# A two-layer encoder trunk on eight cores: weights stored by blocks, V kept position-major in DRAM, denominator columns set in SBUF

## The diff under test

The host passes `w_in` in two arrays: `w_blk`, in which each block of 512 columns lies so that the part of one partition (8 pieces of 512 values) is contiguous, and `w_head`, in which the key, query and gate columns of one head lie likewise (8 pieces of 384 values). A head's weights come with one transfer instead of three, into a view of the ring's slot that is 384 columns wide. `wsT` is laid out in the same manner. V is kept in DRAM as `v_d[position, pair, 256]`, so that a store writes two pairs, 1,024 bytes of each position; its loads fetch 512 bytes for each position, into columns 2 to 257 of the 260 in `vn` and `v16`. The constant 2.0 is no longer set in the staging buffers and stored with V: GpSimd sets the columns beside V in `vn` and `v16` at the start of each head stage, and TensorE waits for that before its first matmul with V.

```diff
@@ -18,6 +18,8 @@
 EPS = 1e-6
 SCALE = 128 ** -0.5
 C_U, C_V, C_ZA, C_Q, C_K, C_VB, C_ZB, C_GA, C_GB = 0, 2048, 4096, 6144, 7168, 8192, 9216, 10240, 11264
+
+BLOCKS = ("V0", "V1", "GA0", "GA1", "GB0", "GB1", "VV0", "VV1", "VV2", "VV3", "U0", "U1", "U2", "U3", "Z0", "Z1", "Z2", "Z3")
 LAYERS = ((0, 4096, 3072), (1, 3072, 2048))
 NEAR_GROUPS = ((3, 3, 3, 3, 3, 3, 3, 3), (3, 3, 3, 3, 2, 2))
 HEADS = 8
@@ -517,15 +519,10 @@
     if w.prev is not None:
         bank, full = w.prev.last
         pool.wait_ge(k.s[f"full{bank}"], full)
-    dst = k.ring[w.slot]
     if name[0] == "H":
-        h = int(name[1:])
-        for i, c in enumerate((C_K, C_Q, C_ZB)):
-            src = k.w_in[l, :, c + h * 128:c + h * 128 + 128].rearrange("(kc k) c -> k kc c", k=128)
-            pool.dma_start(out=dst[:, :, 128 * i:128 * i + 128], in_=src).then_inc(k.s[f"w_in{w.slot}"], 16)
-        return
-    base = {"V": C_VB, "GA": C_GA, "GB": C_GB, "VV": C_V, "U": C_U, "Z": C_ZA}[name[:-1]] + 512 * int(name[-1])
-    src = k.w_in[l, :, base:base + 512].rearrange("(kc k) c -> k kc c", k=128)
+        dst, src = k.ring_h[w.slot], k.w_head[l, int(name[1:])].rearrange("p (kc c) -> p kc c", c=384)
+    else:
+        dst, src = k.ring[w.slot], k.w_blk[l, BLOCKS.index(name)].rearrange("p (kc c) -> p kc c", c=512)
     pool.dma_start(out=dst[:], in_=src).then_inc(k.s[f"w_in{w.slot}"], 16)
 
 
@@ -549,8 +546,9 @@
 def project(pe, k, q, acc, lo, hi):
 
     hT, t0 = rows(k, q.t, 512)
+    w = k.ring_h[q.w.slot] if q.kind in ("k", "q", "zb") else k.ring[q.w.slot]
     for kc in range(lo, hi):
-        i = pe.matmul(acc, lhsT=k.ring[q.w.slot][:, kc, q.col:q.col + 128], rhs=hT[:, kc, t0:t0 + 512],
+        i = pe.matmul(acc, lhsT=w[:, kc, q.col:q.col + 128], rhs=hT[:, kc, t0:t0 + 512],
                       start=(kc == 0), stop=(kc == 7))
     return i
 
@@ -582,7 +580,6 @@
     s, nT = k.s, ntW // 128
     v_d = k.scr[li]["v"]
     xn0 = led0["xn_done"]
-    sq0, hT0, full_ost0 = led0["sq_done"], led0["hT_done"], led0["ost_full"]
 
     def sp_program():
         def load_x(j):
@@ -592,7 +589,7 @@
 
         def load_v(bb):
 
-            src = k.w_in[l, :, C_VB + 512 * bb:C_VB + 512 * bb + 512].rearrange("(kc k) c -> k kc c", k=128)
+            src = k.w_blk[l, BLOCKS.index(f"V{bb}")].rearrange("p (kc c) -> p kc c", c=512)
             for i in range(4):
                 sp.dma_start(out=k.vraw[bb][:, 2 * i:2 * i + 2, :], in_=src[:, 2 * i:2 * i + 2, :]).then_inc(s[f"vraw_in{4 * bb + i}"], 16)
 
@@ -612,8 +609,8 @@
                 continue
             o = q.ost
             sp.wait_ge(s["ost_full"], o + 1)
-            sp.dma_start(out=v_d[q.c * 2:q.c * 2 + 2, q.t * 128:(q.t + 1) * 128, :].rearrange("h p e -> p h e"),
-                         in_=k.ost[o % NOST][:, 0:520].rearrange("p (h e) -> p h e", e=260)).then_inc(s[k.led.stores[o][0]], 16)
+            sp.dma_start(out=v_d[q.t * 128:(q.t + 1) * 128, q.c * 2:q.c * 2 + 2, :],
+                         in_=k.ost[o % NOST][:, 0:512].rearrange("p (h e) -> p h e", e=256)).then_inc(s[k.led.stores[o][0]], 16)
             if li == 0 and q.c == 1 and q.t + 6 < nT:
                 load_x(q.t + 6)
 
@@ -636,10 +633,8 @@
             if kind != "group":
                 continue
             o = q.ost
-            act.wait_ge(s["ones_done"], 2 * NOST * (li + 1))
             staging_free(act, k, o)
-            act.activation(out=k.ost[o % NOST][:, 0:520].rearrange("p (h e) -> p h e", e=260)[:, :, 2:258],
-                           in_=k.ps[:, q.bank, :].rearrange("p (h e) -> p h e", e=256), func=AF.Copy)._wait_ge(
+            act.activation(out=k.ost[o % NOST][:, 0:512], in_=k.ps[:, q.bank, :], func=AF.Copy)._wait_ge(
                 s[f"full{q.bank}"], q.full).then_inc(s["ost_full"], 1)
             if li == 0 and q.c == 1 and q.t + 5 < nT:
                 squares(q.t + 5)
@@ -709,11 +704,6 @@
         if li == 0:
             pool.dma_start(out=k.ident[:], in_=k.ident_d[:, :]).then_inc(s["ident_in"], 16)
             pool.memset(k.neghalf[:], -0.5).then_inc(s["const_done"], 1)
-        else:
-            stores_until(pool, k, full_ost0 - 1)
-        for i in range(NOST):
-            for e in (0, 258):
-                pool.memset(k.ost[i][:, 0:520].rearrange("p (h e) -> p h e", e=260)[:, :, e:e + 2], 2.0).then_inc(s["ones_done"], 1)
         if li == 0:
             for i in range(4):
                 pool.wait_ge(s[f"vraw_in{4 + i}"], 16)
@@ -779,16 +769,16 @@
             if pair:
                 u = v_user(2 * pair - 1, c)
                 sp.wait_ge(s[f"full{u.obank}"], u.ofull)
-            sp.dma_start(out=k.vn[:, 8 * c:8 * c + 8, :],
-                         in_=v_d[pair][1024 * c:1024 * c + 1024, :].rearrange("(j p) e -> p j e", p=128)).then_inc(s[f"vn_in{c}"], 16)
+            sp.dma_start(out=k.vn[:, 8 * c:8 * c + 8, 2:258],
+                         in_=v_d[1024 * c:1024 * c + 1024, pair, :].rearrange("(j p) e -> p j e", p=128)).then_inc(s[f"vn_in{c}"], 16)
 
         def load_v16(pair):
             if pair:
                 u = info["far"][2 * pair - 1][-1]
                 sp.wait_ge(s[f"full{u.obank}"], u.ofull)
             for kb, t0 in ((0, 0), (1, k16_1)):
-                sp.dma_start(out=k.v16[:, kb, :, :], in_=v_d[pair][t0:t0 + 2048, :].rearrange("(s r) e -> s r e", r=16)).then_inc(
-                    s["v16_in"], 16)
+                sp.dma_start(out=k.v16[:, kb, :, 2:258],
+                             in_=v_d[t0:t0 + 2048, pair, :].rearrange("(s r) e -> s r e", r=16)).then_inc(s["v16_in"], 16)
 
         stores_until(sp, k, v_last)
         for i, n in enumerate(x_stores):
@@ -984,6 +974,8 @@
             elif e[0] == "pv":
                 u = e[1]
                 pt, ps = k.pt[u.n % 4], k.ps[:, u.obank, :]
+                if u.n == units[0].n:
+                    pe.wait_ge(s["ones_done"], 4 * (li + 1))
                 pair = u.head // 2
                 if u.kind == "near":
                     for c in sorted({j // 8 for j, _, _ in u.pieces[0]}):
@@ -1043,6 +1035,10 @@
         for i, n in enumerate(x_stores):
             if n:
                 pool.wait_ge(s[f"x_out{i}"], n)
+
+        for c in (1, 258):
+            pool.memset(k.vn[:, :, c:c + 1], 2.0).then_inc(s["ones_done"], 1)
+            pool.memset(k.v16[:, :, :, c:c + 1], 2.0).then_inc(s["ones_done"], 1)
         if li:
             pool.wait_ge(s["bias_done"], 16)
         pool.dma_start(out=k.perm[:], in_=k.perm_d[:, :]).then_inc(s["perm_in"], 16)
@@ -1292,7 +1288,7 @@
         pool.wait_ge(s[f"full{head_end['pe'][0]}"], head_end["pe"][1])
         pool.memset(k.ones[:], 1.0).then_inc(s["const_done"], 1)
         weight("GB1")
-        pool.dma_start(out=k.wsT[:], in_=k.wsT_d[l].rearrange("g q p -> q g p")).then_inc(s["wsT_in"], 16)
+        pool.dma_start(out=k.wsT[:], in_=k.wsT_d[l].rearrange("q (g p) -> q g p", g=16)).then_inc(s["wsT_in"], 16)
         names = ["VV3", "VV2", "VV0", "VV1", "U0", "Z0", "U1", "Z1", "U2", "Z2", "U3", "Z3"]
         lasts = {}
         for e in ev:
@@ -1540,11 +1536,12 @@
     dt = nc.dram_tensor
     k = Kernel()
     x_in = dt("x", [4096, D], F32, kind="ExternalInput").ap()
-    k.w_in = dt("w_in", [2, D, NIN], F32, kind="ExternalInput").ap()
+    k.w_blk = dt("w_blk", [2, len(BLOCKS), 128, 4096], F32, kind="ExternalInput").ap()
+    k.w_head = dt("w_head", [2, HEADS, 128, 3072], F32, kind="ExternalInput").ap()
     k.w_pa = dt("w_pa", [2, DA, D], F32, kind="ExternalInput").ap()
     k.w_pb = dt("w_pb", [2, D, D], F32, kind="ExternalInput").ap()
     k.w_o = dt("w_o", [2, D, D], F32, kind="ExternalInput").ap()
-    k.wsT_d = dt("wsT", [2, 16, 128, 128], F32, kind="ExternalInput").ap()
+    k.wsT_d = dt("wsT", [2, 128, 2048], F32, kind="ExternalInput").ap()
     k.bs_d = dt("bs", [2, 2048], F32, kind="ExternalInput").ap()
     k.gpre_d = dt("g_pre", [2, D], F32, kind="ExternalInput").ap()
     k.gpost_d = dt("g_post", [2, D], F32, kind="ExternalInput").ap()
@@ -1557,7 +1554,7 @@
     out_d = dt("out", [2048, D], F32, kind="ExternalOutput").ap()
     k.scr = []
     for li, (l, ntW, ntF) in enumerate(LAYERS):
-        d = {"v": dt(f"v_d{li}", [4, ntW, 260], BF16).ap(), "o16": dt(f"o16_d{li}", [2, ntF, 129], F32).ap(),
+        d = {"v": dt(f"v_d{li}", [ntW, 4, 256], BF16).ap(), "o16": dt(f"o16_d{li}", [2, ntF, 129], F32).ap(),
              "yb": dt(f"yb_d{li}", [8, 128, ntF], BF16).ap(), "g": dt(f"g_d{li}", [16, 128, ntF], BF16).ap(),
              "s": dt(f"s_d{li}", [16, 128, ntF], BF16).ap(), "a": dt(f"a_d{li}", [16, 128, ntF], BF16).ap(),
              "xo": dt("xmid", [ntF, D], F32).ap() if li == 0 else out_d}
@@ -1569,6 +1566,7 @@
     k.hT = at("hT", [128, 8, 3072], BF16, O_HT)
     k.hTb = at("hTb", [128, 8, 1024], BF16, O_HX)
     k.ring = [at(f"ring{i}", [128, 8, 512], BF16, O_RING + 8192 * i) for i in range(4)]
+    k.ring_h = [at(f"ring_h{i}", [128, 8, 384], BF16, O_RING + 8192 * i) for i in range(3)]
```

(23 more changed lines are left out.)

## What the kernel has to compute

```python
def hybrid_layer(x, ...):                       # two of them, one after the other
    h = rms_norm(x, g_pre)
    proj = h @ w_in                             # [1024] @ [1024, 12288]
    u_a, v_a, z_a, q_b, k_b, v_b, z_b, gate_a, gate_b = split(proj)
    y_a = spatial_gating(gelu(u_a), gelu(v_a), ln_g, ln_b, w_s, b_s) * silu(z_a)
    # 8 heads of 128; (window, dilation) = (128,1), (512,4), (2048,16), centred, ALiBi,
    # combined by their softmax denominators
    y_b = mixture_of_dilations(q_b, k_b, v_b) * silu(z_b)
    m = sigmoid(gate_a + b) * (y_a @ w_pa) + sigmoid(gate_b + b) * (y_b @ w_pb)
    return x + rms_norm(m @ w_out, g_post)
```

## The kernel as it stood

| what | value |
|---|---|
| median of 3 runs | 2,881.53 us (2,881.09 to 2,885.07) |
| profiled execution, its own time | 2,887.78 us |
| its span (slowest core, core 1) | 2,886.2 us |
| spans of the eight cores | 2,858.7 to 2,886.2 us |
| granted TensorE clock, mean by core | 0.984 to 0.987 |
| TensorE matmul busy | 2,696.9 us (93%) |
| VectorE / ScalarE / GpSimd busy | 1,280.7 (44%) / 1,092.9 (38%) / 322.5 us (11%) |
| DMA queue of SyncE / of GpSimd, share of 16 engines | 34.4% / 21.1% |
| DMA packets; under 512 bytes | 414,684; 79,872 |
| chain that ended last | TensorE 75%, DMA 15%, VectorE 4%, ScalarE 3% |

### Profiler output for the unedited kernel

How to read it: one execution, slowest core, us unless ns; L and a number is a source line. 1 busy time by engine, 2 the same in 40 slices (tenths; PEclk the granted TensorE clock), 3 DMA queues, 4 the chain that set the end, 5 groups by cost and what they waited for, 6 DMA issues and landing times.

```text
span 2886.2 us, 51388 instructions; the slowest of 8 cores (2858.7 to 2886.2 us)
## 1 busy us (share of the span) xinstructions
PE 2696.9 (93%) x17384; PEld 1538.8 (53%) x17384; DVE 1280.7 (44%) x2741; ACT 1092.9 (38%) x1949; POOL 322.5 (11%) x392
## 2 busy tenths in 40 slices
PE   5579999998999999999999998999999998999998
PEld 2234555555445544444687773455554454445776
DVE  3232666666248732222455551066563574122343
ACT  3344666665332334343212122455554333442011
POOL 1000112111001100000112121011110010000122
PEclk9899999999999999999999999999999999999999
DMA  7875445643722455463665648646657255684553
GB/s 177 123 130 103 111 109 141 143 109 100 155 51 72 99 143 123 113 151 119 159 178 156 177 133 87 124 113 134 152 124 156 55 105 135 130 185 139 159 158 122
DMA packets 414684, 371.81 MB, mean 129 GB/s; under 512 B 79872, under 2 KB 369920, under 8 KB 412128
## 3 DMA queue, kind: packets, MB, share of 16 engines
q1 hardware_dynamic: 304048, 268.59, 34.4%
q0 software_dynamic: 110384, 99.93, 21.1%
HBM read 311.26 MB, written 127.77 MB: 152 GB/s over the span
## 4 chain that ended last, share of the span: by engine, by line
PE 75%; DMA 15%; DVE 4%; ACT 3%; issue 2%; SPq 1%; POOL 0%; ACTq 0%; DVEq 0%; POOLq 0%
PE ps L553 40%; PE ps L1472 10%; PE ps L1264 8%; PE ps L1460 5%; PE ps L1484 5%; DMA x<-x 4%; DMA v_d<-ost 3%; PE ps L1005 3%; PE ps L971 3%; DMA s_d<-ost 2%; DMA o_d<-stg 2%; DMA g_d<-ost 1%; PE ps L1255 1%; DVE stg L916 1%; ACT ost L641 1%
## 5 line engine op out<-in xcount | busy, mean ns | idle before, releaser
L553 PE MATMUL ps<-hT,ring 128*128 128x512 bf16 x5888 | 1378.4, 381 | 16.9 <-ACT tz L1161 9.9
L553 PEld LDWEIGHTS ps<-hT,ring 128*128 128x128 bf16 x5888 | 566.5, 98 | 602.8 <-issue 30.0
L845 ACT ACTIVATE et<-ps 128x512 bf16<-128x512 f32 (+2 forms) x600 | 319.8, 535 | 270.5 <-PE ps L971 186.0
L1472 PE MATMUL ps<-at,wpa 128*128 128x256 bf16 x2560 | 294.7, 274 | 6.4 <-DMA at<-a_d 6.4
L1264 PE MATMUL ps<-ring,hT 128*128 128x512 bf16 x1280 | 292.2, 379 | 2.8 <-DMA ring<-w_in 2.7
L1472 PEld LDWEIGHTS ps<-at,wpa 128*128 128x128 bf16 x2560 | 251.4, 98 | 37.0 <-issue 6.9
L704 PE MATMUL ps<-ring,hT 128*128 128x512 bf16 x768 | 187.2, 403 | 68.6 <-DVE hT L669 57.6
L1234 DVE TENSOR_TENSOR ost<-ub,zt 128x512 bf16<-128x512 bf16 x160 | 68.1, 425 | 390.2 <-ACT zt L1176 332.2
L1399 ACT ACTIVATE junk<-ps 128x1024 bf16<-128x1024 f32 x40 | 41.0, 1025 | 458.5 <-PE ps L1484 458.5
L894 DVE TENSOR_TENSOR pt<-et,mk 128x512 bf16<-128x512 bf16 (+2 forms) x336 | 130.8, 394 | 173.1 <-ACT et L845 171.9
L1264 PEld LDWEIGHTS ps<-ring,hT 128*128 128x128 bf16 x1280 | 121.0, 98 | 132.4 <-issue 4.5
(11 more groups left out here) (102 smaller groups left out, 2613.7 us busy)
## 6 DMA issues: line engine op xcount, KB each, us to landing
ring<-w_in POOLq DMA_DIRECT2D x34, 1024.0 KB, 12.7
x<-x SPq DMA_DIRECT2D x56, 512.0 KB, 7.2
g_d<-ost SPq DMA_DIRECT2D x160, 128.0 KB, 2.2
s_d<-ost SPq DMA_DIRECT2D x160, 128.0 KB, 1.7
a_d<-ost SPq DMA_DIRECT2D x160, 128.0 KB, 3.1
gt<-g_d SPq DMA_DIRECT2D x160, 128.0 KB, 3.9
at<-a_d SPq DMA_DIRECT2D x20, 1024.0 KB, 8.8
v<-v_d SPq DMA_DIRECT2D x16, 1040.0 KB, 9.0
```

Of the source, the lines that this page charges most:

```text
L553: i = pe.matmul(acc, lhsT=k.ring[q.w.slot][:, kc, q.col:q.col + 128], rhs=hT[:, kc, t0:t0 + 512], start=(kc == 0), stop=(kc == 7))
L845: act.activation(out=k.et[u.n % 4][:, 0:u.width], in_=k.ps[:, u.bank, 0:u.width], func=AF.Exp, scale=SCALE).then_inc(s["exp_done"], 1)
L1472: i = pe.matmul(k.ps[:, q.bank, x * TB:(x + 1) * TB], lhsT=k.wpa[:, c, jc * 128:(jc + 1) * 128], rhs=k.at[q.t % 2][:, c, :], start=(c == 0 ...
```

## Expected

TensorE was taken to bound the kernel as a whole, but loads of x the first layer's V projection. Gains of 42, 9 and 2 us, less at most 1, summed to 52 us: 2,830 us, between 2,805 and 2,860.

## On the chip

Faster: a run takes 1.6% less time than it did.

The changed kernel takes 2,833.39 us (median of 4 runs, 2,831.03 to 2,843.56) against 2,881.31 us before (now median of 4): ratio 0.9839, 95% interval 0.9812 to 0.9865. The profiled execution's spans are 2,807.7 to 2,829.8 us by core; their mean fell by 54 us, from 2,872.6 to 2,818.4. The profiled execution before took 2,887.8 us, 6 us more than its median, so some of these 54 us are that execution's.

The account below looks back on a forecast made before the run.

Parts of the forecast that it names:

- The loads of x pace layer 0's V projection: Layer 0's V projection, 30 to 245 us: x lands in about 6 us instead of 9.2; 14 links by 3 us, 42 us gained.
- The stores of V are slow for their rows of 520 bytes: V's stores, ahead of x's loads in one queue: 520-byte rows land in 7.1 us, the gate's 1,024-byte rows in 2.2 us.
- Layer 1's projection gains 9 us: Second layer's V projection: stores stop pacing it, which gains 9 us of TensorE's 11 idle ones.
- The start and less traffic elsewhere give 2 us: Kernel start and stretches outside the V projections: a gain of 2 us in all.
- The head weights' one long load helps: Head weights: three loads of short rows become one of long rows, counted with x landing sooner; no size of its own.
- Against it stand four memsets and finer loads of V by stride, at most 1 us: Added memsets and strided V loads cost at most 1 us, since they are issued long before their readers.
- the strongest way to a slower kernel: x lands no sooner, 16 strided V loads take 12.8 instead of 9.0 us, half exposed: 2,910 us; chance of slower 0.04.

## Looking back

### Why the prediction was right, and where one of its steps failed

The kernel went from 2,881.3 to 2,833.4 us (ratio 0.9839, interval 0.9812 to 0.9865), where 2,830 was forecast. Outright: the main cause is V's layout in DRAM. Its stores had rows of 520 bytes; with rows of 1,024 bytes they land in 1.9 instead of 7.1 us, the loads of x in the same queue take half as long (from 60 to 145 us on core 1, a packet of them 219 instead of 444 ns in the mean and a load 4.4 instead of 9.1 us in the median), and layer 0's V projection ends at 159 instead of 213 us (mean of the cores). The second half of the change, the weights' layout, made the kernel no faster: alone it gave a ratio of 0.9997 (0.9983 to 1.0010), and within the changed kernel the long packets of its blocks cost about 16 us (2,833.4 against 2,817.2 us).

- *The loads of x pace layer 0's V projection, in links of one load and 3.2 us for two tiles.* Right, and the term was too small: 42 us, by a landing time of 6 us instead of 9.2, where the projection's end came 53.5 us sooner (50 without the sooner start of its first matmul). The loads land in 4.5 us, so after the first 65 us the chain left them, and TensorE set the pace with 3.9 us a tile (4.2 was reckoned). Part of that is the clock: TensorE was granted 0.97 instead of 0.89 of it in this projection, in which it idled 8 instead of 62 us, and a V matmul took 387 instead of 403 ns (mean over both layers).
- *The stores of V are slow for their rows of 520 bytes.* Right, and for the rows' length of 520 rather than for the number of pieces: with V kept by pairs, in twice as many pieces of 512 bytes, the stores landed in 2.1 us and the ratio was 0.9840. By the Trainium skill, "DMA: Bandwidth & Descriptors", section "How a descriptor splits into AXI transactions", a piece is cut into transactions of 256 bytes and a leftover, with more of them where it doesn't start at a multiple of 256. In DRAM, rows of 520 bytes have such a leftover and starts off that grid, rows of 512 and 1,024 don't. The runs agree in direction but don't show the transactions, and did not separate the length from the alignment.
- *Layer 1's projection gains 9 us, as its stores stop pacing it.* Right, and too small: its V matmuls take 83.6 instead of 95.1 us and its last store is issued 1 instead of 6 us after the last of them, while the output stage before it gained nothing; 15.5 us together. ScalarE's waits for the stores fell from 47 to 65 us a core to 2 to 4 us.
- *The start and less traffic elsewhere give 2 us.* The first V matmul starts 3.4 us sooner. That is the weights' doing, with long or short pieces: it starts at 22 to 23 us in every kernel that keeps a block in one place of DRAM, and at 26 us with V's layout alone.
- *The head weights' one long load helps.* Wrong in the place where it was to count: with V's new layout and the old weights the first projection ended at 160.5 to 166.1 us on the four cores whose clock was like the changed kernel's there, of which 3.4 us are the later start, and with all weights in short pieces it ended at 157.8 us, as early as with long ones (159.3). Beside the old V layout the weights' layout helped it by 13 us, and that was lost again later.
- *"Against it stand four memsets and finer loads of V by stride, at most 1 us."* This step failed: the sum of what stands against it left out the weights. 17 us were given back, 7.5 and 9.4 us in the stretches from the last head to the spatial bias. It wasn't the loads of V by stride, though they rose from 9.0 to 15.3 us, more than the 12.8 us that the strongest way to a slower kernel reckoned with: with those loads in pieces of 8,320 bytes the two stretches stayed at 209 to 216 and 146 us. Nor was it V: with the new weights and the old V the two stretches took 211.3 and 145.3 us as well. It was the length of the blocks' packets, 8,192 instead of 1,024 bytes, 624 instead of 96 ns. While the gate's stores wait, packets of the stores and of the weights start one for one (170 and 181 of them in 7.5 us). A store of 128 KB is 128 packets, 8 for each of the 16 DMA engines; with one packet of weights before each, an estimate from these durations is 8 x (624 + 59) ns = 5.5 us a store, where a gate group comes every 1.7 us, and 8 x (96 + 59) ns = 1.2 us with short packets. The writes to the staging buffers came 4.2 to 5.6 us apart in the burst, and its stores landed in 13.0 instead of 6.4 us. With the same blocks in 1,024-byte packets the stores of the burst landed in 6.7 us, the stretches returned to 203.4 and 137.0 us, and the kernel took 2,817.2 us (0.9765, interval 0.9747 to 0.9783). By the Trainium skill, the same page, section "Queues, rings and completion order", a DMA engine goes round its queues by whole packets, typically of 9 to 17 descriptors each. A packet of this profile is a single piece; the counts agree with queues that take turns, and don't show how many pieces go at a turn.

So the forecast total was near the measured one by luck: a gain that was reckoned too small by 18 us (53.5 + 15.5 against 42 + 9) met a loss that wasn't seen, of 17 us.

Open: on cores with a clock of 0.985 or more, the spans with V's layout alone are 2,809 us in the mean of 24, with all weights in short pieces 2,801 us in the mean of 44, and in the changed kernel 2,821 us in the mean of 32. Of the 8 us that the weights' layout in short pieces seems worth, the sooner start explains 3.4; the rest isn't settled, as the run with V's layout alone has only two executions in its ratio (interval 0.9817 to 0.9935). The burst was looked at packet by packet in layer 1; that layer 0's 7.5 us have the same cause rests on the kernel with short pieces, where both stretches returned.

### What to carry to other kernels

Try rows of 512 or 1,024 bytes where a DMA writes to DRAM: here a constant column that made them 520 cost the transfers behind them far more than its own bytes, and could be set where the data is read. Longer packets made a load faster here and the small stores of the other queue slower; where small stores with few staging buffers run beside large prefetches that nobody waits for, try short pieces for the prefetches. When half of a change is said to reduce traffic, price it also in the stretch where its transfers meet others, not only where the gain is sought.

### What the runs showed of the hardware that was not expected

What stores with 520-byte rows cost doesn't stand in their own packets: these took 38 ns (mean), those of 1,024 bytes 47, but a 4,096-byte packet of a load of x took 444 ns beside them and 219 ns beside 1,024-byte rows. While packets of 8,192 bytes and of 1,024 bytes waited in two queues, they started one for one (181 and 170 in 7.5 us). DMA moved 213 GB/s in the 27 us of the burst with weights in packets of 8,192 bytes, and 217 and 207 GB/s with packets of 1,024: the long ones brought no bandwidth there. And a load of 1 MB that went from 9.0 to 15.3 us, holding its issuing queue for up to 8.8 us, cost nothing that the comparison could show (the two stretches where time was lost stayed lost when it was put back to long pieces).
